# An earlier load of the output weights, and output products spread over two PSUM banks

**Trace summary.** One profiled execution on the slowest core, in us unless ns is written; L12 is line 12 of the kernel. 1 busy time (PEld: TensorE's weight loads), 2 busy tenths in 40 slices (PEclk: granted clock), 3 DMA queues, 4 the chain that ended last, 5 costly groups with the idle time before them and its releaser, 6 DMA issues.

```text
span 1385.4 us, 20013 instructions
## 1 busy us (share of the span) xinstructions
PE 1333.9 (96%) x6806; PEld 1105.9 (80%) x6806; DVE 981.4 (71%) x932; ACT 797.3 (58%) x773; POOL 159.7 (12%) x249
## 2 busy tenths in 40 slices
PE   8799999999999899979999999999999999999996
PEld 6789898979767677468888888888888888888884
DVE  5533334355558585258888888888889888888885
ACT  4433333344545433036777777777777777777773
POOL 2344430001300000120001001010010010100100
PEclk8899999999979899989999999999999999999998
DMA  9688877312340764669999999999999999999981
GB/s 288 199 261 225 273 214 216 110 69 75 84 116 1 233 173 107 231 261 354 376 363 371 398 379 376 383 361 405 378 367 401 375 375 383 369 399 379 366 325 38
DMA packets 168662, 382.89 MB, mean 276 GB/s; under 512 B 45419, under 2 KB 82875, under 8 KB 166307
## 3 DMA queue, kind: packets, MB, share of 16 engines
q1 hardware_dynamic: 160907, 360.79, 72.9%
q0 software_dynamic: 7712, 21.53, 5.5%
HBM read 373.24 MB, written 27.03 MB: 289 GB/s over the span
## 4 chain that ended last, share of the span: by engine, by line
PE 92%; DVE 3%; ACT 1%; DMA 1%; issue 1%; POOL 0%; SPq 0%; DVEq 0%; ACTq 0%; POOLq 0%
PE PS L1746 25%; PE PS L1747 25%; PE PS L1748 25%; PE PS L2052 3%; PE PS L2098 2%; PE PS L2170 1%; PE PS L1957 1%; PE PS L1947 1%; PE PS L2006 1%; DMA LR<-rotary_gathered 1%; PE PS L1771 1%; PE PS L1985 1%; PE PS L2085 1%; PE PS L2124 1%; PE PS L1920 1%
## 5 line engine op out<-in xcount | busy, mean ns | idle before, releaser
L1168 DVE TENSOR_TENSOR LOW<-RAW,UH 128x2048 fp32r<-128x2048 f32 x275 | 628.1, 2292 | 139.2 <-ACT UH L794 139.1
L794 ACT CAST UH<-RAW 128x2048 fp32r<-128x2048 f32 x275 | 526.3, 1915 | 245.0 <-PE PS L1748 245.0
L1746 PE MATMUL PS<-UH,XH 128*128 128x512 f32 (+1 forms) x768 | 288.0, 375 | 1.6 <-DVE XL L1621 1.6
L1747 PE MATMUL PS<-LOW,XH 128*128 128x512 f32 (+1 forms) x768 | 286.3, 373 | 0.0
L1748 PE MATMUL PS<-UH,XL 128*128 128x512 f32 (+1 forms) x768 | 285.7, 372 | 0.0
L1746 PEld LDWEIGHTS PS<-UH,XH 128*128 128x128 f32 x768 | 144.7, 188 | 27.3 <-DVE XL L1621 1.8
L1748 PEld LDWEIGHTS PS<-UH,XL 128*128 128x128 f32 x768 | 144.4, 188 | 25.5
L1747 PEld LDWEIGHTS PS<-LOW,XH 128*128 128x128 f32 x768 | 144.7, 188 | 24.5
L1746 PE MATMUL PS<-UH,ATH 128*128 128x512 f32 x352 | 138.6, 394 | 1.9 <-DVE ATL L1637 1.9
L1748 PE MATMUL PS<-UH,ATL 128*128 128x512 f32 x352 | 138.1, 392 | 0.0
L1747 PE MATMUL PS<-LOW,ATH 128*128 128x512 f32 x352 | 137.8, 391 | 0.0
(11 more groups left out here) (333 smaller groups left out, 1760.9 us busy)
## 6 DMA issues: line engine op xcount, KB each, us to landing
RAW<-in_moe_w_down SPq DMA_DIRECT2D x88, 1024.0 KB, 5.6
RAW<-in_moe_w_gate SPq DMA_DIRECT2D x64, 1024.0 KB, 5.6
RAW<-in_moe_w_up SPq DMA_DIRECT2D x64, 1024.0 KB, 5.5
RAW<-in_moe_w_gate SPq DMA_DIRECT2D x24, 768.0 KB, 7.6
RAW<-in_moe_w_up SPq DMA_DIRECT2D x24, 768.0 KB, 8.1
PAIR<-in_ffn_w_gate SPq DMA_DIRECT2D x11, 1024.0 KB, 7.0
PAIR<-in_ffn_w_up SPq DMA_DIRECT2D x11, 1024.0 KB, 9.9
RAW<-in_ffn_w_down SPq DMA_DIRECT2D x11, 1024.0 KB, 5.9
```

The costliest lines, as they stand in the source:

```text
L794: nc.scalar.copy(dst, src).then_inc(unit_high, 1)
L1168: V_.tensor_tensor(dst, src, high.bitcast(F32), ALU.subtract).then_inc(unit_low, 1)
L1746: mm(out, wh, xh, start=start, stop=False, skip_group_check=True)
L1747: mm(out, wh, xl, start=False, stop=False, skip_group_check=True)
```

**Old kernel.**

| what | us |
|---|---|
| median of 3 runs (1377.9 to 1389.25) | 1378.93 |
| the profiled execution, its own time | 1386.97 |
| its span | 1385.4 |
| TensorE busy | 1333.9 (96%) |
| VectorE busy | 981.4 (71%) |
| ScalarE busy | 797.3 (58%) |
| last prompt scores on TensorE: start, duration | 445.78, 0.60 |
| granted TensorE clock, 450 to 465 / 465 to 480 / 480 to 495 / 495 to 510 | 0.73 / 0.92 / 0.89 / 1.00 |
| chain, last batch: steps end, next steps start | 555.78, 556.55 |

**Reference program.**

```python
def mla_attend(q_nope, q_pe, q_pos, k_pos, ckv, kpe, w_uk, w_uv):
    q_lat = jnp.einsum('bqhn,chn->bqhc', q_nope, w_uk)
    s = jnp.einsum('bqhc,btc->bhqt', q_lat, ckv) + jnp.einsum('bqhr,btr->bhqt', q_pe, kpe)
    s = s.astype(jnp.float32) * ATTN_SCALE
    s = jnp.where(mask[None, None], s, -1e30)
    p = jax.nn.softmax(s, axis=-1).astype(ckv.dtype)
    o_lat = jnp.einsum('bhqt,btc->bqhc', p, ckv)
    return jnp.einsum('bqhc,chv->bqhv', o_lat, w_uv)

# mla_attention ends with
    return o @ w_o
# and the layer with
    xp = xp + mp; xs = xs + ms
```

**Patch.** The load of WO no longer waits until the last prompt output is copied (`s_oc`), but until the last prompt scores are made (`s_mm`). The first four products alternate between PSUM banks 5 and 6 in place of bank 6 alone, so the wait of a product is for the sum of the product before the last. Two steps move to batch 0, ahead of its values (behind a wait for WO, which stood at the start of batch 1); the last batch has two steps ahead of its values and four behind, where it had four ahead of its turned probabilities, two ahead of its values and two behind.

```diff
@@ -618,7 +618,7 @@
         load_rotary(2)
-        sp.wait_ge(s_oc, H // 2)
+        sp.wait_ge(s_mm, NAU)
         sp.wait_ge(ql_ev, 5)
         sp.dma_start(WO[:, :, :], a["mla_w_o"][0].rearrange("(k p) n -> p k n", p=P)).then_inc(wukvo_in, 16)
@@ -2047,8 +2047,8 @@
             t, half = MIXED[i // 2], i % 2
-            if k == 0 and 1 <= i < 4:
-                pe.wait_ge(x_mixed, i)
+            if k == 0 and 2 <= i < 4:
+                pe.wait_ge(x_mixed, i - 1)
@@ -2073,12 +2073,8 @@
         for b in range(NB):
-            if b == 1:
-                pe.wait_ge(wukvo_in, 16 * 3)
             if 0 < b < NB - 1:
                 decode_scores(b + 1)
-            elif b:
-                fill(b, 4)
             pe.wait_ge(d_exp, 2 * b + 2)
@@ -2088,7 +2084,9 @@
             if b:
                 latent_turn(b - 1)
-                fill(b, 2)
+            else:
+                pe.wait_ge(wukvo_in, 16 * 3)
+            fill(b, 2)
@@ -2098,7 +2096,7 @@
             if b:
-                fill(b, 2)
+                fill(b, 2 if b < NB - 1 else 4)
             else:
                 decode_scores(1)
@@ -2289,7 +2287,7 @@
-MIX_UNITS = [b for b in range(1, NB - 1) for _ in range(4)] + [NB - 1] * 8
+MIX_UNITS = [0] * 2 + [b for b in range(1, NB - 1) for _ in range(4)] + [NB - 1] * 6
@@ -2298,3 +2296,3 @@
 def mix_bank(i):
-    return 6 if i < 4 else i - 1
+    return 5 + i % 2 if i < 4 else i - 1
```

**Forecast.** TensorE was taken to set the end, without a gap from 495 to 555 us and 99% busy at the end. Front -4 us and back -2.6 us sum to -6.6 us, 1372.3 us; predicted 1372.5 us, range 1368 to 1378.

**After the run.** New time over old: 0.9948, so faster.

| | before | after |
|---|---|---|
| median of 16 runs each, us | 1382.45 | 1374.26 |
| lowest, highest | 1377.9, 1389.25 | 1370.14, 1385.67 |
| ratio, 95% interval | | 0.9948 [0.9927, 0.9969] |
| profiled execution: time / span | 1386.97 / 1385.4 | 1383.99 / 1382.4 |
| TensorE busy | 1333.9 (96%) | 1338.1 (97%) |

By the ratio the kernel is 0.52% faster (0.31 to 0.73%), 7.2 us of 1382 (4.3 to 10.1). The kernel before, 1378.93 us in its first 3 runs, took 1382.45 in 16.

What follows compares the result with a forecast made beforehand.

Steps and rivals of the forecast that it cites:

- the early load at the first two sample batches (4 us): Front, first two sample batches: steps +2.5 us, waits and slow values -5.4 us, clock -1 us; net -4 us.
- Weights land in 12 to 14 us, about when the first probabilities are turned: Output weights' load: started about 446.4 on an idle queue, takes 12 to 14 us, lands near 460.
- The two steps cost 2.5 us net of the gap at the first batch: Batch 0: two products at the lower clock cost about 3.4 us, less the 0.87 us gap: +2.5 us.
- One microsecond of clock given back at the first batch: First batch: the clock rises during the values, giving back 1 us.
- 5.4 us at batch 1: Batch 1: 2.77 us idle, slow values (5.38 instead of 3.45 us) and about 0.7 us behind go: -5.4 us.
- The 0.7 us: Batch 1: about 0.7 us saved on the product behind the values, part of the -5.4 us.
- 2.6 us at the last batch: Last batch: loses two products, 1.8 us, and the 0.77 us gap for the shared bank's sum; net -2.6 us.
- What is saved ahead of the expert layers carries to the end: Expert layers to the end: savings ahead of them carry through, as TensorE is 99% busy at the end.

**Why the prediction was right.**

The prediction was 1372.5 us, 6.6 us less than the 1378.93 us of the kernel before, most of it from the early load at the first two sample batches (4 us) and the rest from the last batch (2.6 us). Measured: 1374.26 us, and by the ratio 7.2 us less (4.3 to 10.1) than a kernel before that took 1382.45 us in 16 runs. The waits that it named for the first two batches and the last one were there and went. That the two savings agree to 0.6 us is luck in part: the stages that it priced gave 2.1 us more than forecast in the traces, and stretches that it did not price moved by 1.5 to 3.7 us either way.

**The main cause.** The main cause is the early start of the 4 MB load of the output weights. Before, it was in the DMA queue when the keys of a later batch were issued behind it. Their last part needed 8.81 us to land, VectorE stood 3.93 us for it, and its next work, the copy of batch 1's turned probabilities, kept TensorE idle for 2.77 us; behind the idle time the values ran in part at the lower clock, 5.38 instead of 3.62 us. Started when the prompt scores are done, the load has landed before the keys are issued. The stretch from batch 0's first turn to the end of batch 1 shows it:

- With the early load alone it fell from 32.94 to 25.16 us, about 2.3 of it by a higher clock at its start.
- With the early load and a useless copy of the same 4 MB at the old time it was 33.09 us again; VectorE again waited 4.1 us for the keys and TensorE 3.74 us for VectorE.
- With two banks and the new last batch, and no steps at batch 0, it took 32.10 us with the late load and 26.37 us with the early one. The clock started alike in these two, so this pair gives the cleanest price: 5.7 us.

Which wait the late load costs depends on the execution. In the kernel before TensorE waited 0.57 us for the weights and 2.77 us behind the keys, in the kernel with two banks, new last batch and late load 2.17 us for the weights and 0.43 us ahead of the values.

The whole times are less clear. The changed kernel with the old start of the load was slower than the kernel before (1.0061 [1.0026, 1.0096]), as TensorE then waits 10.5 us for the weights; so without the early load there is no gain. But the early load alone gave 3.2 us (-0.7 to 7.2), put on top of two banks and the new last batch it gave 0.3 us (0.9990 [0.9964, 1.0016] against 0.9992 [0.9965, 1.0018]), and the kernel with the useless copy was as slow as before (1.0000 [0.9972, 1.0027]). The only part of the gain that the times nearly resolve, with intervals that just overlap, is the pair of steps at batch 0 on top of all the rest, 5.8 us (0.9948 [0.9927, 0.9969] against 0.9990 [0.9964, 1.0016]). They need the weights early, so this too rests on the load. How the 7.2 us divide is shown by the traces of single executions, not by the times.

The Trainium skill, page "DMA: Bandwidth & Descriptors", section "Two DMAs through the same engine are not ordered", says that descriptors in one queue of one DMA engine start in order, though an earlier one may still be writing when a later one completes. The keys that landed late behind 4 MB agree with it (8.81 us, and 4.44 us in a kernel where the load had landed before), the 4.1 us wait behind the useless copy too.

**The terms, one by one** (intervals between starts in the timelines of the kernel before and the changed one):

- Weights land in 12 to 14 us, about when the first probabilities are turned: right, 13.0 us, landed at 462.4, ahead of the end of the turn near 464.
- The two steps cost 2.5 us net of the gap at the first batch: right, 2.34 us (from the first turn to the values 3.02 us before, 5.36 after).
- One microsecond of clock given back at the first batch: too small. The values went from 6.69 to 3.85 us, and from their start to the next product 2.84 us came back.
- 5.4 us at batch 1, as 2.77 us idle, 1.9 us of slow values and 0.7 us on the product behind them: the first two are right (2.93 and 1.77 us). The 0.7 us did not exist; that product took 1.97 us in both kernels. Not counted was TensorE's own wait for the weights, 0.57 us before and none after; the stretch around it became 0.76 us shorter. These two misses cancel.
- 2.6 us at the last batch: right, 2.74 us (from the end of batch 6 to the first output of the sample heads 15.57 us before, 12.83 after).
- What is saved ahead of the expert layers carries to the end: right to 1.6 us. From the first expert unit to the end the eight profiled executions took 767.0 us or 768.5 to 768.6.

So the saving up to the sample heads is 8.71 us in the two traces, where 6.6 was forecast, and the mis-sized term is the clock at the first batch. From there to the first expert unit 3.53 us were given back in this pair of executions, 1.27 of them in the heads' products, at the lower clock. The prediction had put that stretch at nothing.

**The clock at the first batch.** TensorE waits 2.4 us ahead of the first turn in all eight profiled executions. In three the clock was low right behind it (turn 1.94 us: before, after, early load with useless copy), in five it was still high (1.06 or 1.07 us). The three are those that came to this turn last, at 458 to 462 us against 449 to 454. What comes next depends on the gap of 0.9 us ahead of the values. With the gap: 6.69 and 6.67 us for the values where the clock was low, 6.51, 6.51 and 5.25 us where it had been high, so it fell in the gap or behind it. With the two steps in the gap: 3.85 us where it was low, 3.62 us where it was high. One kernel waited 10.5 us for the weights in this place; its steps took 3.76 us and its values 3.85. The steps thus do more than fill 0.9 us, and this may be why the kernel without them measured only 0.10% under the one before (0.9990 [0.9964, 1.0016]), where 4 to 5 us were expected. By number of executions this is a pattern, not a proof.

The Trainium skill, page "TensorE: Matmul & The Clock Gate", section "What's actually happening", calls the number of slow matmuls variable between runs of one kernel. The eight executions here, though of eight kernels, fit this: the same wait of 2.4 us was followed by either clock.

**What stays open.** The sample batches up to the heads and the whole times do not agree in every kernel. Over this stretch the changed kernel without its early load is 1.2 us longer than the kernel before (114.21 against 113.05 us), by the ratio about 8 us; the early load alone is 7.7 us shorter, by the ratio 3.2 us. Taken on to the first expert unit the two are +4.5 and -5.4 us, nearer to the ratios.

Part of the gain may be given back as a rule. From the sample heads to the first expert unit the three executions in which TensorE had stood idle in batch 1 for the late 4 MB or behind them (the kernel before, the useless copy, and the late load with two banks and new last batch) took 45.3 to 45.7 us, the other five 46.8 to 49.1. Why was not tried.

A single trace also hides much. The last prompt scores, ahead of anything that the change touches, started between 436.3 and 448.3 us in the eight executions. These 12 us of spread are more than the whole gain.

**What to carry to other kernels.**

A load whose target comes free early is worth issuing then, even if its data is needed much later: here what no longer queued behind it made the first two batches 5.7 us shorter, though the whole times could not resolve this. Look for it where another tile's wait ends in a DMA while a large transfer lands. A short idle time on TensorE costs more than itself when the clock is low or falls behind it (2.77 us idle, 1.76 us of slow values), so a few independent matmuls are well placed exactly there, provided that their operands have landed: with the weights late the same two steps made the kernel 0.61% slower. A product that ends in the middle of a batch's work gains from a second bank (2.0 us here for two such places).

**What the runs showed of the hardware.**

- 4 MB on an otherwise idle queue landed in 12.6 to 13.0 us (five kernels with the early start). With keys issued 7 to 8 us behind it, it landed in 16.3 and 16.8 us in two kernels and in 12.9 us in a third, so what made it late in the two stays open. The last part of the keys landed in 8.81 us behind it and in 4.44 us without it.
- One idle time of 2.4 us ahead of the same instructions was followed by the low clock in three executions and by the high one in five, in kernels whose code up to there is the same but for the place of one load. A profile is one draw of it: with the same code for the first two batches and the early load, the stretch took 25.16 us in one kernel and 26.37 us in another (values 5.25 and 6.51 us).
- The useless copy to memory of 4 MB took 15.4 us and delayed the keys as the load to SBUF did (4.1 and 3.9 us of VectorE's wait).
